# A two-block transformer layer kernel on one core: where the attention half of the output projection stands among the RWKV work

## The chip, the cores and the metric

The kernel runs on one core of a Trainium2 chip. A core has a matmul engine (TensorE, PE in the profile, with PEld for its weight loads), a vector engine (VectorE, DVE), a scalar engine (ScalarE, ACT), a general engine (GpSimd, POOL) and a queue that only issues DMAs (SyncE, SP). Each runs its own list of instructions in order; they wait for one another through semaphores. The metric is the time of one execution on the device in microseconds (us).

## The reference, cut to what matters

Two blocks run one after the other on 512 tokens of width 1024. The first is the one that is changed:

```
h = rms_norm(x, g_mix); proj = h @ w_in
mla_out = rms_norm(mla_group(...), g_mla_out)       # 8 heads, 512 columns
rw_out  = rwkv7_group(feat, ...)                    # 8 heads of 64, 512 columns
x = x + concatenate([mla_out, rw_out]) @ w_o        # the output projection
x = x + hier_moe(rms_norm(x, g_ffn), ...)           # router, 32 experts
```

`rwkv7_group` is a recurrence over the tokens: per head a 64x64 state is decayed, changed by one rank and read at each token:

```
sa = einsum('bhvk,bhk->bhv', state, -kk_t)
state = state * d_t + sa * b_t + v_t * k_t
y_t = einsum('bhvk,bhk->bhv', state, r_t)
```

The output projection needs `mla_out` for the first four of its eight slices of 128 inputs and `rw_out` for the other four. Since `mla_out` is there before the recurrence starts, the first half of the product (the "latent half") can be computed and added to x while the recurrence is worked on.

## The kernel before

Everything is laid out with features on the 128 partitions and the 512 tokens along a row, so a tile of one feature block is 128x512 in fp32. TensorE writes into eight PSUM banks of 128x512. Which result goes to which bank is set by a list of job names (`job_names`): job number n uses bank n mod 8, and a job may start to write only when the reader of the job eight places earlier has emptied the bank (`emptied`). `filled` waits for the writer, `taken` for the reader.

The RWKV group goes in four blocks c = 0 to 3 of 128 features (two heads each). A block is worked on in two lists of parts:

- `rwkv_prepare(c)`: `rows` (the low-rank products for decay, a and gate on TensorE, L695, L697, L701; tanh on ScalarE; the running sum over 64 tokens and more on VectorE; the transpose of v on TensorE, L827), `root` (the sum of squares for kk, L707; its root and the exponentials on ScalarE; eight products on VectorE), `bonus` (L712), `turned` (three transposes, L827), `blocks` (the 64x64 products within chunks of 64 tokens, L727, masked on VectorE), `keyed` (L739), and then the inverse of a triangular 64x64 matrix per head and chunk. It is built in five levels n = 2, 4, 8, 16, 32: `cross` multiplies the two factors (L835), VectorE masks the product into XX; `grow` multiplies XX with them twice (jobs `iy` and `iz`, L835), and VectorE adds the two to TI and TT. At the end `read` (L765).
- `rwkv_scan(c)`: eight `step` and `state` parts, one for each chunk of 64 tokens (L780 to L810, with the copy of `US` on VectorE, L1232, between `step` and `state` and the update of the state behind it), then the norm of the result.

`rwkv_order` writes the order out: the preparation of block 0 stands alone; that of block c+1 is interleaved with the scan of block c, one part of each by turns; the scan of block 3 stands alone. All engines walk through the same order, each with its own function (`rwkv_pe`, `rwkv_dve`, `rwkv_act`).

`latent_half(pe, m, ks)` is the latent half of output block m (m = 0 to 7, 128 outputs each): four products of 128x128 weights with H, 128x512, into the bank of job `wp{m}`. Each fp32 product is two instructions on TensorE, so a half is eight matmul records (L503). VectorE then adds the bank to X (`add_latent_half`). Two output blocks belong to each c: 2c and 2c+1. Their weights are loaded long before: the last two loads are issued by SP just as the RWKV work starts (L2284, L2285), followed by one DMA that clears `sorted_x`, 8.7 MB, for a later stage (L2286).

In the kernel before, products 0 and 1 of half 2c stand in `rows` behind the gate's product, products 2 and 3 in `root` behind L707, and all four of half 2c+1 in `bonus` behind L712. VectorE adds 2c at the end of `root` and 2c+1 at the end of `bonus`.

Of the kernel before, what the change touches and what calls it, by code (L numbers as in the profile page):

```python
# [104 lines left out]


LEVELS = (2, 4, 8, 16, 32)
PRODUCTS = {"abT": ("AT", "BT"), "ab": ("BT", "AT"), "ak": ("KT", "AT"), "br": ("BT", "RT"), "kr": ("KT", "RT")}


def rwkv_prepare(c):

    for part in ("rows", "root", "bonus", "turned", "blocks", "keyed"):
        yield part, c, 0
    for lev in LEVELS:
        yield "cross", c, lev
# [27 lines left out]

def rwkv_jobs(part, c, n):

    return {"rows": [f"ru{c}", f"ra{c}", f"rg{c}", f"wp{2 * c}", f"rt{c}_v"], "root": [f"rkk{c}"], "bonus": [f"rb{c}", f"wp{2 * c + 1}"],
            "turned": [f"rt{c}_{x}" for x in "bka"], "blocks": [f"m{x}{c}_{hh}" for x in PRODUCTS for hh in range(2)],
            "keyed": [f"rwk{c}"], "cross": [f"ix{c}_{n}"], "grow": [f"iy{c}_{n}"] + ([f"iz{c}_{n}"] if n != 32 else []),
            "read": [f"rta{c}_{pp}" for pp in range(2)],  # L150
            "step": [f"cu{c}_{n}", f"cy{c}_{n}"] + ([f"cs{c}_{n}"] if n < NCH - 1 else []), "state": [],
            "mean": [f"gm{c}"], "spread": [f"gv{c}"], "output": []}[part]
# [58 lines left out]
def build(nc, ts_, out):  # L211
# [40 lines left out]
    with ExitStack() as ctx:  # L252
# [128 lines left out]
        def bank_of(job):  # L381
            return bank[JOB[job][1] % 8]
# [3 lines left out]
        def tt(o, a, b, op):  # L386
            return V.tensor_tensor(o, a, b, op)  # L387
# [107 lines left out]
        def latent_half(pe, m, ks):  # L495

            w = out_weights(pe, m, True)
            if ks[0] == 0:
                pe.e.wait_ge(*pe.emptied(f"wp{m}"))
                if m == 0:  # L500
                    pe.e.wait_ge(*pe.nth("mla_out", 4))
            for k in ks:
                i = mm(bank_of(f"wp{m}")[:, :], w[:, k, :], H[:, k, :], start=k == 0, stop=k == 3)  # L503
            if ks[-1] == 3:
                i.then_inc(pe.fills(f"wp{m}"), 1)
# [181 lines left out]
        def rwkv_pe(pe, part, c, n):  # L687
            e, q = pe.e, c % 2
            if part == "rows":
# [9 lines left out]
                if c == 0:  # L699
                    pe.e.wait_ge(*pe.nth("gl_in", 1))  # L700
                mm(bank_of(f"rg{c}")[:, :], par(w1, W1, "g2", c * P, P), RAW[:, 13, 1:513], start=True, stop=True).then_inc(pe.fills(f"rg{c}"), 1)  # L701
                latent_half(pe, 2 * c, range(0, 2))
                turn_feature(pe, c, "v", RAW[:, 8 + c, 1:513])
            elif part == "root":
                pe.e.wait_ge(*pe.emptied(f"rkk{c}"))
                pe.e.wait_ge(*pe.nth("kksq", c + 1))
                mm(bank_of(f"rkk{c}")[:, :], cc("blk64"), W["SQ"], start=True, stop=True).then_inc(pe.fills(f"rkk{c}"), 1)  # L707
                latent_half(pe, 2 * c, range(2, 4))
            elif part == "bonus":
                pe.e.wait_ge(*pe.emptied(f"rb{c}"))  # L710
                pe.e.wait_ge(*pe.nth("rkr", c + 1))
                mm(bank_of(f"rb{c}")[:, :], cc("blk64"), W["YB"], start=True, stop=True).then_inc(pe.fills(f"rb{c}"), 1)  # L712
                latent_half(pe, 2 * c + 1, range(4))
            elif part == "turned":
                pe.e.wait_ge(*pe.nth("hats", c + 1))
                for x, src in (("b", W["BH"]), ("k", W["KH"]), ("a", W["AT"])):
# [29 lines left out]
            elif part == "grow":  # L746
# [6 lines left out]
                if n != 32:  # L753
                    pe.e.wait_ge(*pe.emptied(f"iz{c}_{n}"))
                    i = block_products(bank_of(f"iz{c}_{n}"), W["XX"], W["TT"])
                    i.then_inc(pe.fills(f"iz{c}_{n}"), 1)
            elif part == "read":
                for pp in range(2):
                    pe.e.wait_ge(*pe.emptied(f"rta{c}_{pp}"))
                pe.e.wait_ge(*pe.taken(f"rt{c}_a"))  # L760
                pe.e.wait_ge(*pe.taken(f"iy{c}_32"))
                for i_ in range(NT):
                    for hh in range(2):
                        for pp, tp in enumerate(halves_):
                            i = mm(bank_of(f"rta{c}_{pp}")[halves_[hh], 64 * i_:64 * i_ + 64], W["TKA"][tp, fe(hh, i_)],  # L765
                                   W[f"TI{q}"][tp, blk(hh, i_)], start=True, stop=True)
                            if i_ == NT - 1 and hh == 1:
                                i.then_inc(pe.fills(f"rta{c}_{pp}"), 1)
            elif part == "step":
                i_, pp = n // 2, n % 2  # L770
                tp = halves_[pp]
                pe.e.wait_ge(*pe.emptied(f"cu{c}_{n}"))
                ps = bank_of(f"cu{c}_{n}")
                if n == 0:
                    pe.e.wait_ge(*pe.taken(f"rwk{c}"))
                else:
                    pe.e.wait_ge(*pe.taken(f"rta{c}_0"))
                    pe.e.wait_ge(*pe.taken(f"rta{c}_1"))
                    pe.e.wait_ge(*pe.taken(f"cs{c}_{n - 1}"))
                    mm(ps[tp, 0:P], W[f"RD{q}"][:, tk(n)], W["ST"], start=True, stop=True)  # L780
                for hh in range(2):
                    i = mm(ps[tp, halves_[hh]], W[f"TI{q}"][tp, blk(hh, i_)], W[f"KV{q}"][tp, fe(hh, i_)],
                           start=n == 0, stop=True, skip_group_check=True)
                i.then_inc(pe.fills(f"cu{c}_{n}"), 1)
                pe.e.wait_ge(*pe.emptied(f"cy{c}_{n}"))
                py = bank_of(f"cy{c}_{n}")
                if n:
                    mm(py[:, 0:64], W["ST"], W[f"RT{q}"][:, tk(n)], start=True, stop=True)
                for hh in range(2):
                    mm(py[halves_[hh], 0:64], W[f"TKV{q}"][tp, fe(hh, i_)], W[f"MR{q}"][tp, blk(hh, i_)],  # L790
                       start=n == 0, stop=True, skip_group_check=True)
                if n < NCH - 1:
                    pe.e.wait_ge(*pe.emptied(f"cs{c}_{n}"))
                    ps = bank_of(f"cs{c}_{n}")
                    for hh in range(2):
                        mm(ps[halves_[hh], 0:64], W[f"TKK{q}"][tp, fe(hh, i_)], W[f"TKV{q}"][tp, fe(hh, i_)],
                           start=True, stop=True, skip_group_check=True)
            elif part == "state":
                i_, pp = n // 2, n % 2
                tp = halves_[pp]  # L800
                pe.e.wait_ge(*pe.taken(f"cu{c}_{n}"))
                if n < NCH - 1:
                    ps = bank_of(f"cs{c}_{n}")
                    for hh in range(2):
                        i = mm(ps[halves_[hh], 0:64], W[f"TKB{q}"][tp, fe(hh, i_)], W["US"][tp, halves_[hh]],
                               start=False, stop=True, skip_group_check=True)
                    i.then_inc(pe.fills(f"cs{c}_{n}"), 1)
                py = bank_of(f"cy{c}_{n}")
                for hh in range(2):
                    i = mm(py[halves_[hh], 0:64], W["US"][tp, halves_[hh]], W[f"MB{q}"][tp, blk(hh, i_)],  # L810
                           start=False, stop=True, skip_group_check=True)
                i.then_inc(pe.fills(f"cy{c}_{n}"), 1)
            elif part == "mean":
                pe.e.wait_ge(*pe.emptied(f"gm{c}"))
                pe.e.wait_ge(*pe.taken(f"cy{c}_{NCH - 1}"))
                mm(bank_of(f"gm{c}")[:, :], cc("blk64"), W["YS"], start=True, stop=True).then_inc(pe.fills(f"gm{c}"), 1)
            elif part == "spread":
                pe.e.wait_ge(*pe.emptied(f"gv{c}"))
                pe.e.wait_ge(*pe.nth("gnsq", c + 1))
                mm(bank_of(f"gv{c}")[:, :], cc("blk64"), W["GS"], start=True, stop=True).then_inc(pe.fills(f"gv{c}"), 1)  # L820
# [332 lines left out]
        def add_latent_half(dv, m):  # L1153

            dv.e.wait_ge(*dv.filled(f"wp{m}"))
            tt(X[:, m, :], X[:, m, :], bank_of(f"wp{m}")[:, :], ALU.add).then_inc(dv.takes(f"wp{m}"), 1)

        def rwkv_dve(dv, part, c, n):
# [20 lines left out]
            elif part == "root":  # L1179
# [9 lines left out]
                tt(c64(w["BH"]), c64(w["BT"]), dc, ALU.mult).then_inc(dv.chained(), 1)  # L1189
                tt(c64(w["KH"]), c64(w["KT"]), dc, ALU.mult).then_inc(dv.tells("hats"), 1)  # L1190
                V.tensor_copy(w[f"DC{q}"], c64(w["EL"])[:, :, 63]).then_inc(dv.chained(), 1)
                add_latent_half(dv, 2 * c)
            elif part == "bonus":
                dv.e.wait_ge(*dv.filled(f"rb{c}"))
                tt(w[f"BON{q}"], bank_of(f"rb{c}")[:, :], v_, ALU.mult).then_inc(dv.takes(f"rb{c}"), 1)
                add_latent_half(dv, 2 * c + 1)
            elif part == "blocks":
                def masked(x, o, mask, hh):

# [18 lines left out]
            elif part == "cross":  # L1218
                dv.e.wait_ge(*dv.filled(f"ix{c}_{n}"))
                tt(c64(w["XX"]), c64(bank_of(f"ix{c}_{n}")[:, :]), over(f"lev{n}", NCH), ALU.mult).then_inc(dv.takes(f"ix{c}_{n}"), 1)  # L1220
            elif part == "grow":
                dv.e.wait_ge(*dv.nth("tinv", c + 1)) if n == 2 else dv.e.wait_ge(*dv.taken(f"iy{c}_{n // 2}"))
                dv.e.wait_ge(*dv.filled(f"iy{c}_{n}"))
# [1331 lines left out]
```

## Time and profile before

| | |
|---|---|
| median of 3 runs | 2639.8 us (2637.98 to 2640.9) |
| the profiled execution | 2640.59 us |
| its span (first to last instruction) | 2638.8 us |
| RWKV, block 0 prepared alone | about 288 to 348 us |
| blocks 1, 2, 3 prepared beside the scans of 0, 1, 2 | about 348 to 410, 410 to 471, 471 to 533 us |
| scan of block 3 alone | about 533 to 563 us |
| rest of the output projection (L631) | from 563 us |

The profile gives for each engine when it is busy and, for an instruction before which its engine sat idle, what released it. A matmul record's length is partly modelled: records overlap, so the pace of a row of matmuls is read from their starts. "Issue" as a releaser means that the engine waited for nothing the profile shows. PEclk is the TensorE clock that was granted, 1.00 for 2.4 GHz and 0.50 for 1.2 GHz.

### The profile page before, as it was taken

Reading aid. Unit: us, or ns where it says so; the run is one execution under the profiler, and the core shown is the slowest. Engines: PE = TensorE matmul, PEld = TensorE weight load, DVE = VectorE, ACT = ScalarE, POOL = GpSimd, SP = SyncE. Lnnn points to the kernel's source line nnn. Section 1 sums busy time; section 2 is a strip of 40 time slices with the busy share of each in tenths; the row PEclk is TensorE's granted clock in tenths of the full one; section 3 lists DMA queues with packets and bytes.
Section 4 is the critical chain, followed back from the end, with each engine's and each line's share of the span. In section 5 each row is a group of like instructions: output and inputs, shape, how many; then the busy total and the mean of one; then the engine's idle time right before and its main releaser. Section 6 shows DMA issues by size and latency. Waiting matters only on the chain.

```text
span 2638.8 us, 31519 instructions
## 1 busy us (share of the span) xinstructions
PE 2372.0 (90%) x12362; PEld 1666.6 (63%) x12362; DVE 1110.6 (42%) x1933; ACT 734.5 (28%) x1148; POOL 653.7 (25%) x284
## 2 busy tenths in 40 slices
PE   7989678886778759989999999998988999999998
PEld 2334356544223228656887888886764888888887
DVE  2365555522110132375226666403165534677610
ACT  2333312211111112433223333212343323333321
POOL 0000000001000013321444444443321344444443
PEclk9999888876888869999999999999999999999999
DMA  5101600034999842211332333222220233333322
GB/s 190 43 29 33 136 22 2 2 146 159 379 412 408 360 151 88 72 48 42 97 98 92 96 96 98 91 92 84 88 64 24 85 98 90 96 96 98 101 79 89
DMA packets 80459, 301.86 MB, mean 114 GB/s; under 512 B 6944, under 2 KB 7328, under 8 KB 79808
## 3 DMA queue, kind: packets, MB, share of 16 engines
q1 hardware_dynamic: 72864, 277.96, 31.1%
q10 hardware_dynamic: 5152, 13.58, 1.3%
q0 software_dynamic: 2304, 8.39, 0.9%
q8 instruction: 96, 1.57, 0.3%
q14 instruction: 43, 0.35, 0.0%
HBM read 283.85 MB, written 24.97 MB: 117 GB/s over the span
## 4 chain that ended last, share of the span: by engine, by line
PE 79%; DMA 8%; DVE 6%; issue 3%; ACT 3%; POOL 0%; SPq 0%; DVEq 0%; ACTq 0%; another core or an unknown queue 0%; POOLq 0%
PE bank L1739 12%; PE bank L1740 12%; PE bank L1741 12%; DMA arena<-in_stream 5%; PE bank L528 5%; PE bank L1413 3%; PE bank L1876 3%; PE bank L1877 3%; PE bank L1875 3%; DVE arena L387 2%; PE bank L1724 2%; PE bank L1726 2%; PE bank L1725 2%; PE bank L835 2%; DVE arena L393 2%
## 5 line engine op out<-in xcount | busy, mean ns | idle before, releaser
L1484 POOL TENSOR_TENSOR ring_low<-ring,W_high 128x1024 fp32r<-128x1024 f32 x264 | 638.1, 2417 | 1032.7 <-ACT W_high L397 1032.7
L1739 PE MATMUL bank<-H_high,W_high 128*128 128x512 f32 x1408 | 556.6, 395 | 10.7 <-ACT arena L397 5.5
L1741 PE MATMUL bank<-H_high,ring_low 128*128 128x512 f32 x1408 | 550.4, 391 | 0.0
L1740 PE MATMUL bank<-H_low,W_high 128*128 128x512 f32 x1408 | 550.3, 391 | 0.0
L397 ACT ACTIVATE W_high<-ring 128x1024 fp32r<-128x1024 f32 x264 | 279.6, 1060 | 907.7 <-PE bank L1741 557.5
L1739 PEld LDWEIGHTS bank<-H_high,W_high 128*128 128x128 f32 x1408 | 265.3, 188 | 80.9 <-issue 18.5
L1741 PEld LDWEIGHTS bank<-H_high,ring_low 128*128 128x128 f32 x1408 | 265.6, 189 | 56.2
L1740 PEld LDWEIGHTS bank<-H_low,W_high 128*128 128x128 f32 x1408 | 265.7, 189 | 55.7 <-issue 1.4
L393 DVE SCALAR_TENSOR_TENSOR arena<-arena,bank 128x512 f32<-128x512 f32 (+2 forms) x116 | 55.6, 482 | 478.0 <-ACT arena L401 261.5
L397 ACT ACTIVATE arena<-bank 128x512 f32<-128x512 f32 (+4 forms) x231 | 104.9, 469 | 461.6 <-PE bank L810 112.7
L1468 POOL DMA_INDIRECT sorted_x<-arena x8 | 7.8, 978 | 633.6 <-DVE arena L387 631.4
L393 DVE SCALAR_TENSOR_TENSOR arena<-arena 128x512 f32<-128x512 f32 (+4 forms) x63 | 120.2, 1908 | 99.4 <-ACT arena L401 98.8
L1876 PE MATMUL bank<-arena_split,W_high 128*128 128x512 f32 x352 | 138.7, 394 | 0.0
L387 DVE TENSOR_TENSOR arena<-arena 128x512 f32<-128x512 f32 (+5 forms) x159 | 132.4, 838 | 13.0 <-ACT arena L401 9.8
L1877 PE MATMUL bank<-arena_split,ring_low 128*128 128x512 f32 x352 | 137.5, 391 | 0.0
L1875 PE MATMUL bank<-arena_split,W_high 128*128 128x512 f32 x352 | 137.4, 390 | 0.0
L528 PE MATMUL bank<-H,ring 128*128 128x512 f32 (+1 forms) x288 | 133.1, 608 | 2.3 <-DVE H L393 2.3
L401 ACT ACTIVATE arena<-arena 128x512 f32<-128x512 f32 (+2 forms) x180 | 107.2, 618 | 96.2 <-DVE arena L2155 38.6
L393 DVE SCALAR_TENSOR_TENSOR X<-bank,X 128x512 f32<-128x512 f32 x32 | 22.1, 691 | 233.6 <-PE bank L1877 219.1
L393 DVE SCALAR_TENSOR_TENSOR arena<-arena,p 128x512 f32<-128x512 f32 x104 | 102.0, 981 | 40.8 <-ACT arena L401 39.0
L1394 PE MATMUL bank<-arena 128*64 128x512 f32 x512 | 115.2, 602 | 1.4 <-DVE arena L1370 1.4
L1413 PE MATMUL bank<-arena 128*64 128x512 f32 x256 | 85.4, 829 | 28.4 <-DMA arena<-in_stream 26.3
(228 smaller groups left out, 2999.1 us busy)
## 6 DMA issues: line engine op xcount, KB each, us to landing
ring<-in_stream SPq DMA_DIRECT2D x289, 512.0 KB, 3.5
arena<-in_stream SPq DMA_DIRECT2D x32, 2048.0 KB, 13.6
arena<-in_stream SPq DMA_DIRECT2D x32, 1024.0 KB, 10.7
sorted_x<-in_zero_row SPq DMA_DIRECT2D x1, 8704.0 KB, 47.9
arena<-sorted_x SPq DMA_DIRECT2D x17, 512.0 KB, 15.9
sorted_y<-arena ACTq DMA_DIRECT2D x16, 512.0 KB, 7.0
X<-in_x SPq DMA_DIRECT2D x1, 2048.0 KB, 9.0
out<-X ACTq DMA_DIRECT2D x8, 256.0 KB, 2.9
```

What stands on the lines that cost most here:

```text
L387: return V.tensor_tensor(o, a, b, op)
L393: return V.scalar_tensor_tensor(out=o, in0=a, scalar=s, in1=b, op0=op0, op1=op1)
L397: return S.activation(o, i, f)
L528: i = mm(o, w[:, k, 0:32] if m == 3 else w[:, k, :], H[:, k, :], start=k == 0, stop=k == KD - 1)
L1413: i = mm(pss[n][64 * x:64 * x + 64, :], HIDT[:, k, 64 * x:64 * x + 64], DOWN[:, 2 * x + k, 512 * n:512 * n + 512], start=k == 0, stop=k == 1)
L1484: G.tensor_tensor(ring_low[:, slot, :], ring[:, slot, :], W_high[:, s % 2, :].bitcast(F32), ALU.subtract).then_inc(po.tells("w_split"), 1)
L1739: mm(ps[:, :], wh[:, k, :], H_high[:, k, :], start=k == 0, stop=False)
L1740: mm(ps[:, :], wh[:, k, :], H_low[:, k, :], start=False, stop=False)
L1741: i = mm(ps[:, :], wl[:, k, :], H_high[:, k, :], start=False, stop=k == KD - 1)
L1875: mm(ps[:, :], wh[:, t_ % TPS, :], high, start=k == 0, stop=False)
L1876: mm(ps[:, :], wh[:, t_ % TPS, :], low, start=False, stop=False)
L1877: i = mm(ps[:, :], wl[:, t_ % TPS, :], high, start=False, stop=k == KF - 1)
```

## The change

`LATENT_AT = (2, 8)` is new. The half of output block 2c is now computed whole at the end of `grow` of level 2, behind the products `iy` and `iz`, and that of block 2c+1 at the end of `grow` of level 8. VectorE adds them in `cross` of the next level (4 and 16), behind the mask of XX. The three old places are empty. The jobs' names move in the list with them, so many jobs between get another bank; the number of instructions, what they compute and the DMAs are the same.

```diff
+LATENT_AT = (2, 8)
@@ def rwkv_jobs
-    return {"rows": [f"ru{c}", f"ra{c}", f"rg{c}", f"wp{2 * c}", f"rt{c}_v"], "root": [f"rkk{c}"], "bonus": [f"rb{c}", f"wp{2 * c + 1}"],
+    return {"rows": [f"ru{c}", f"ra{c}", f"rg{c}", f"rt{c}_v"], "root": [f"rkk{c}"], "bonus": [f"rb{c}"],
...
-            "keyed": [f"rwk{c}"], "cross": [f"ix{c}_{n}"], "grow": [f"iy{c}_{n}"] + ([f"iz{c}_{n}"] if n != 32 else []),
+            "keyed": [f"rwk{c}"], "cross": [f"ix{c}_{n}"], "grow": [f"iy{c}_{n}"] + ([f"iz{c}_{n}"] if n != 32 else []) + ([f"wp{2 * c + LATENT_AT.index(n)}"] if n in LATENT_AT else []),
@@ def rwkv_pe: rows, root, bonus
-                latent_half(pe, 2 * c, range(0, 2))
...
-                latent_half(pe, 2 * c, range(2, 4))
...
-                latent_half(pe, 2 * c + 1, range(4))
@@ def rwkv_pe: grow
                     i.then_inc(pe.fills(f"iz{c}_{n}"), 1)
+                if n in LATENT_AT:
+                    latent_half(pe, 2 * c + LATENT_AT.index(n), range(4))
@@ def rwkv_dve: root, bonus
-                add_latent_half(dv, 2 * c)
...
-                add_latent_half(dv, 2 * c + 1)
@@ def rwkv_dve: cross
+                if n // 2 in LATENT_AT:
+                    add_latent_half(dv, 2 * c + LATENT_AT.index(n // 2))
```

Line numbers of the changed kernel differ a little: L503 becomes L504, L712 becomes L711, L387 becomes L388; L780 to L835 stay. In the orders below a product is one row, not two records.

TensorE, first places, where block 1 is prepared beside the scan of block 0: L707 is `root`, L780 to L796 are `step`, L805 and L810 are `state`, L712 is `bonus`. Before:

```order
L707 MATMUL bank<-arena,cst 128x512
L503 MATMUL bank<-H,ring 128x512 x2
L780 MATMUL bank<-arena 64x128
L782 MATMUL bank<-arena 64x64 x2
L788 MATMUL bank<-arena 128x64
L790 MATMUL bank<-arena 64x64 x2
L796 MATMUL bank<-arena 64x64 x2
L805 MATMUL bank<-arena 64x64 x2
L810 MATMUL bank<-arena 64x64 x2
L712 MATMUL bank<-arena,cst 128x512
L503 MATMUL bank<-H,ring 128x512 x4
L780 MATMUL bank<-arena 64x128
```

The same place now:

```order
L707 MATMUL bank<-arena,cst 128x512
L780 MATMUL bank<-arena 64x128
L782 MATMUL bank<-arena 64x64 x2
L788 MATMUL bank<-arena 128x64
L790 MATMUL bank<-arena 64x64 x2
L796 MATMUL bank<-arena 64x64 x2
L805 MATMUL bank<-arena 64x64 x2
L810 MATMUL bank<-arena 64x64 x2
L711 MATMUL bank<-arena,cst 128x512
L780 MATMUL bank<-arena 64x128
```

`step` 2 (the last row) now follows `bonus` directly, and `step` 1 follows `root`.

TensorE, second place: level 2 of block 1's inverse, whose `iy` and `iz` are the row of 32 at L835, with `state` 5 and level 4's `cross` (16 at L835) behind it. Before:

```order
L796 MATMUL bank<-arena 64x64 x2
L835 MATMUL bank<-arena 64x64 x32
L805 MATMUL bank<-arena 64x64 x2
L810 MATMUL bank<-arena 64x64 x2
L835 MATMUL bank<-arena 64x64 x16
```

The same place now:

```order
L796 MATMUL bank<-arena 64x64 x2
L835 MATMUL bank<-arena 64x64 x32
L504 MATMUL bank<-H,ring 128x512 x4
L805 MATMUL bank<-arena 64x64 x2
L810 MATMUL bank<-arena 64x64 x2
L835 MATMUL bank<-arena 64x64 x16
```

A whole latent half now stands ahead of the state's products and of the next `cross`; level 8 looks the same.

TensorE, third place, block 0, where nothing stands beside the inverse. Before, from the transposes (L827) on:

```order
L827 MATMUL bank<-cst,arena 128x128 x12
L727 MATMUL bank<-arena 64x64 x80
L739 MATMUL bank<-arena 64x64 x16
L835 MATMUL bank<-arena 64x64 x224
L765 MATMUL bank<-arena 64x64 x16
```

And now:

```order
L827 MATMUL bank<-cst,arena 128x128 x12
L725 MATMUL bank<-arena 64x64 x80
L737 MATMUL bank<-arena 64x64 x16
L835 MATMUL bank<-arena 64x64 x48
L504 MATMUL bank<-H,ring 128x512 x4
L835 MATMUL bank<-arena 64x64 x96
L504 MATMUL bank<-H,ring 128x512 x4
L835 MATMUL bank<-arena 64x64 x80
L765 MATMUL bank<-arena 64x64 x16
```

The two halves cut the inverse's run of 224 products behind level 2 (48) and behind level 8 (96 more).

## Rows read from the trace of the kernel before

**Rows 1.** Stages: length, busy time of PE, PEld, DVE, ACT, POOL, clock, DMA.

```profile
284.00:349.00 65.00, 40.31 (x719) 30.80 (x718) 31.06 (x57) 13.76 (x23) 0.00 (x0) 0.82 0.71 151
384.00:404.00 20.00, 19.24 (x476) 16.34 (x470) 12.06 (x25) 2.12 (x6) 0.00 (x0) 1.00 0.02 3
```

**Rows 2.** Waits of 349 to 534 us: who for whom, total, times, longest.

```profile
PE bank L796 <- DVE X L387: 14.2, 3, 5.2
DVE X L387 <- PE bank L503: 10.0, 3, 3.4
```

**Rows 3.** Timeline, block 1's `root` and `bonus`: start, length, instruction, idle before.

```profile
358.78 0.69 ACT L401 ACTIVATE arena<-bank,small 128x512 f32<-128x512 f32 x1 [0.29 <-PE bank L707]
...
365.78 0.69 DVE L387 TENSOR_TENSOR X<-X,bank 128x512 f32<-128x512 f32 x1
366.50 0.29 DVE L1232 COPY arena<-bank 64x128 f32<-64x128 f32 x1
366.52 0.48 PE L796 MATMUL bank<-arena 64*64 64x64 f32 x4 [3.78 <-DVE X L387]
366.85 0.48 PE L805 MATMUL bank<-arena 64*64 64x64 f32 x4
367.47 2.07 PE L712 MATMUL bank<-arena,cst 128*128 128x512 f32 x2
369.33 4.29 PE L503 MATMUL bank<-H,ring 128*128 128x512 f32 x8
373.56 0.43 PE L780 MATMUL bank<-arena 128*64 128x128 f32 x2
...
375.27 1.53 PE L827 MATMUL bank<-cst,arena 128*128 128x128 f32 x12
```

**Rows 4.** Timeline, one step and its state at the low clock, scan of block 3.

```profile
534.89 0.66 PE L780 MATMUL bank<-arena 128*64 128x128 f32 x2 [0.44 <-DVE arena L1243]
536.20 0.29 DVE L1232 COPY arena<-bank 64x128 f32<-64x128 f32 x1 [1.46 <-PE bank L782]
537.20 0.42 PE L805 MATMUL bank<-arena 64*64 64x64 f32 x4
```

**Rows 5.** Timeline, one latent half at the full clock, block 0.

```profile
297.13 3.60 PE L503 MATMUL bank<-H,ring 128*128 128x512 f32 x8
```

**Rows 6.** All waits of PE, 384 to 404 us.

```profile
PE bank L780 <- DVE arena L393: 0.4, 2, 0.2
PE bank L805 <- DVE arena L1232: 0.4, 1, 0.4
```

**Rows 7.** Timeline of PE, block 0's products and inverse.

```profile
312.67 1.25 PE L727 MATMUL bank<-arena 64*64 64x64 f32 x35 [6.38 <-issue]
...
322.98 3.82 PE L835 MATMUL bank<-arena 64*64 64x64 f32 x71 [4.29 <-issue]
...
332.61 1.97 PE L835 MATMUL bank<-arena 64*64 64x64 f32 x40 [3.13 <-issue]
335.40 5.08 PE L835 MATMUL bank<-arena 64*64 64x64 f32 x96 [0.83 <-issue]
341.32 3.24 PE L835 MATMUL bank<-arena 64*64 64x64 f32 x96 [0.83 <-issue]
```

**Rows 8.** DMA queues, 303 to 313 us: packets, MB, share of 16 engines.

```profile
q1 hardware_dynamic: 500, 2.05, 99.1%
q8 instruction: 1, 0.02, 0.6%
```

**Rows 9.** Single microseconds, columns as in the first group.

```profile
336.00:337.00 1.00, 1.00 (x24) 1.00 (x23) 0.00 (x0) 0.00 (x0) 0.00 (x0) 0.50 0.19 70
369.00:370.00 1.00, 1.00 (x2) 0.34 (x1) 0.42 (x1) 0.00 (x0) 0.00 (x0) 0.50 0.07 16
371.00:372.00 1.00, 1.00 (x4) 0.46 (x3) 0.00 (x0) 0.00 (x0) 0.00 (x0) 1.00 0.00 0
```

## The prediction

> **What bounds the kernel now.** Only the RWKV stage is touched, so its stages come first (busy time by stage) [rows 1]. Preparing block 0 (284 to 349 us) leaves TensorE and VectorE idle for much of the time. Blocks 1 to 3 take some 62 us each (the table's stages), and where the inverse stands beside the scan (384 to 404 us in block 1) TensorE is busy for 19.24 of 20 us at the full clock, VectorE for 12.06. Everything behind the stage (rest of the projection, norm, router) waits for its end, so what the stage gains or loses is taken over by the whole time.
>
> Second, the waits of blocks 1 to 3 [rows 2] name the old places: TensorE waits three times, 14.2 us in all, at L796 for VectorE's addition to X, and VectorE waits three times, 10.0 us in all, for L503. The timeline of block 1 shows what of this costs time [rows 3]. VectorE ends `root` with the addition (365.78), and only then copies US for `step` 1 (366.50), for which TensorE's `state` (L805, 366.85) waits. The wait of 3.78 us at L796 is a bank wait, but nearly all of it would be there anyway, since `state` needs the copy. Behind `bonus` (L712) the eight records of half 3 keep TensorE from 369.33 to 373.56 [rows 3] while VectorE sits idle for up to 3.4 us [rows 2]: they lie wholly on the path.
>
> Third, the waits of TensorE between 384 and 404 us, all of them: 0.8 us [rows 6]. TensorE sets the pace there. Fourth, block 0 [rows 7]: TensorE pauses for 6.38, 4.29 and 3.13 us with "issue" as the reason, and runs on at 312.67, 322.98 and 332.61.
>
> **What the change removes, blocks 1 to 3.** (a) The addition ahead of the copy: the copy starts at 365.78 instead of 366.50, `state` and `bonus` follow 0.7 us earlier. (b) Half 2c+1 behind `bonus`: 373.56 − 369.33 = 4.2 us in block 1 [rows 3]; VectorE's three waits for it are 10.0 us with 3.4 the longest, so alike [rows 2], and I take 4.2 for each. (c) Half 2c: nothing. Its first two products stand in `rows`, where TensorE then waits for VectorE; its last two stand in the wait at L796. ScalarE's root waited 0.29 us for L707 [rows 3], so nothing there hangs on them either. What (b) gives is not all kept. At 369 us the clock was 0.50 and it was 1.00 only from 371 us, in the midst of the half [rows 9], so `step` 2 and `state` 2 ran at the full clock before and come now while it is low. At the full clock the way from L780 to the transposes behind it takes 375.27 − 373.56 = 1.7 us [rows 3]. At the low one L780 to L805 alone is 537.20 − 534.89 = 2.3 us, and L810 and its end make it 2.7 [rows 4]. That is 1.0 us back. Gain per block 0.7 + 4.2 − 1.0 = 3.9, three blocks **11.7 us**. The bounds: 14.7 us if the clock costs nothing, and about 5 if it stays low through the transposes and `step` 3 as well (some 2 us more per block).
>
> **What it adds, blocks 1 to 3.** A half at the full clock is 3.60 us long [rows 5]; its last record overlaps what follows (records last 0.59 and start 0.43 apart), so it takes 8 x 0.43 = 3.4 us of TensorE. Two halves in each of three blocks stand between `grow`'s products and the state's, in a stretch where TensorE waits for nothing but two times 0.2 us at L780 and once 0.4 [rows 6]. The wait at L780 is for the state's update, which VectorE did behind the two additions of `grow`; with a half ahead of `state` these are over by then, so 0.2 us per block is covered. The 0.4 us at L805 belongs to a part ahead of level 2. Sum 6 x 3.4 − 3 x 0.2 = 20.0, with the rounding kept **20.0 us**, and bounds of 18 (0.4 us covered each time) and 21.5. VectorE's additions, 0.69 us each, now stand behind the masks of levels 4 and 16. Behind them are queued the copy of US (level 4) or the subtraction of the mean (level 16) and then `grow`'s additions, which wait for products that TensorE issues 1 to 2 us later; with 8 of 20 us free on VectorE I cost them at nothing, and they would cost 6 x 0.7 = 4 us if that cover were gone. The new banks: a half's bank is asked for again by the job eight places later, which is a `cross` or `step` of a later part, long after VectorE has added it; no new bank wait is costed.
>
> **Block 0.** Its front loses both halves and both additions, and ScalarE's transposed copy and root come some 1.7 us earlier, but TensorE runs into the first pause anyway. The three pauses are told by their spacing: between the first and the second stand 126 matmul records, between the second and third 127 (71 and 56), each with its weight load, and the restarts are 10.3 and 9.6 us apart [rows 7]. In these 10 us the DMA engines are full with the clearing of `sorted_x` (99.1%), and one packet of 0.02 MB passes on the instruction queue [rows 8]. I read them as TensorE waiting for its next stretch of instructions behind that DMA. Then the restart times are set by the DMA and not by the work: half 0 (eight records, at about 323 us) falls into the stretch before the third restart, and the 3.13 us pause takes it in. Half 1 comes behind the last pause and costs its 3.4 us. Something is given back: the pause before 332.61 was followed by the low clock from 333.6 to 340 us [rows 9], and the run of 96 products took 5.08 us at it and 3.24 at the full clock [rows 7]. With the pause filled, that 1.8 us may go. 3.4 − 1.8 = 1.6, and 0.2 for what sticks out of the pause: **1.8 us**. The bounds: nothing (a further gain from earlier restarts) and 6.9 (neither half hidden, clock as before).
>
> The Trainium skill ("Runtime: NRT & Kernel Launch", section "Instruction fetch mechanics") says that instructions come in blocks of 256, the next fetched while the current one runs, and that this is hidden because dispatch is slower than the fill. The first part agrees with 126 and 127 pairs of records between pauses; the second does not, with 13.8 us of pauses in this trace. By the page nothing would wait for the fetch, no pause would take in half 0, and the term would be its upper bound, 6.9 us.
>
> **Sum.** 20.0 + 1.8 − 11.7 = +10.1 us. Against the profiled execution, 2640.59, that is 2650.7; its time is 0.8 above the median, so 2649.9 on the runs' scale, **2650 us**.
>
> **Rivals.**
>
> *The front is worth more than it looks (same).* The clock penalty does not come, the gain is 14.7, the additions cost 18 to 19, block 0 nothing: +4 us, 2644. For it: the clock rises at a moment that depends on what went before, and block 0's term may be zero. Against: three blocks show the same low clock at the same place. 0.13.
>
> *The half is hidden in the inverse (faster).* The place is the turn from `grow` to the next `cross`: this needs TensorE to wait there for VectorE's additions. In block 0 the 0.83 us waits stand at the other turn, between `cross` and `grow` [rows 7]. With block 0 at nothing, a half would have to cost 1.0 us instead of 3.4: 6 x 1.0 − 11.7 = −5.7, 2634; it is faster from there on down, and no slower from 1.9 us per half. Against: a run of 96 products without a wait contains exactly that turn, and TensorE waits for 0.8 us of 20. 0.05.
>
> *The clock stays low (slower by more).* The old halves were 3.4 us of dense work in the sparse front. Without them the clock may not come back before the 64x64 products of `blocks`. Price: 2 us more per block, and in `blocks` up to 1 more, 2658. For it: 369 to 371 us, and that the scan of block 3, which is sparser, stays at the low clock throughout, as in its step [rows 4]. Against: TensorE is without a long wait from `state` 1 on. 0.12. The Trainium skill ("TensorE: Matmul & The Clock Gate", section "What's actually happening") has the throttled clock as the default and activity as what lifts it, which is why moving dense work out of a sparse stretch speaks against this change; by that rule the time would be this rival's.
>
> *Block 0 hides nothing.* The pauses have another cause and move with the work: 6.9 instead of 1.8, 2655. 0.10.
>
> *It does not do what it says.* The order shows the halves moved and nothing else, so I give this nothing.
>
> **How the numbers follow.** Forecast (+5.5 to +15) 0.60, same 0.13, faster 0.05, low clock 0.12, block 0 0.10. Slower by over 0.2% (5.3 us, about what a measurement of this kernel can tell from no change) is 0.60 + 0.12 + 0.10 = 0.82, within 0.13, faster 0.05. The range reaches to the same-case's 2643 and to the low clock's 2658.
>
> **What would show it.** In the trace after: (1) no wait at L796 for X; L780 right behind L711 in blocks 1 to 3, transposes about 3.9 us earlier against the start of each block. (2) The eight records of L504 on TensorE in the inverse, about 3.4 us each, with no PE wait swallowed; each block about 2.8 us longer (64 to 65 us instead of 62). (3) In block 0 pauses with "issue" at about 312, 322 and, smaller or gone, 332 us; its `read` about 2 us later. (4) The clock at 0.50 under `step` 2. I am wrong if TensorE had idle time in the inverse that the records do not show, or if the additions on VectorE delay the copy of US.

## The result and the profile after

| | before | changed |
|---|---|---|
| median | 2639.5 us (6 runs, 2638.0 to 2641.5) | 2659.9 us (6 runs, 2657.0 to 2661.8) |
| ratio | | 1.0076, 95% interval 1.0063 to 1.0089 |
| span of the profiled execution | 2638.8 us | 2660.0 us |

Every median and ratio here leaves out three executions that took 3969 us or more. Slower, as forecast, but by 20.4 us and not by 10.5, and 1.9 us beyond the range. The two spans differ by 21.2 us. Cut at the first product of each block's `rows` (L695 before, L696 now) and at the first product of the rest of the projection, they differ like this:

| stretch, us | before | changed | difference |
|---|---|---|---|
| start to RWKV | 287.64 | 289.24 | +1.60 |
| block 0 prepared | 60.46 | 60.37 | −0.09 |
| block 1 beside scan 0 | 61.86 | 68.28 | +6.42 |
| block 2 beside scan 1 | 61.50 | 68.29 | +6.79 |
| block 3 beside scan 2, scan 3 | 92.78 | 99.25 | +6.47 |
| the rest, to the end | 2074.56 | 2074.57 | +0.01 |

The first line has nothing to do with the change: in the profiles below RWKV starts between 283.2 and 289.1 us. The rest behind RWKV, which no change here touches, took 2068.0 to 2074.6 us in them. So lengths of blocks tell more than whole spans, and they are used from here on. They are from one profiled execution of each kernel. Blocks 1 to 3 hold the loss, 6.4 to 6.8 us each, where 2.8 was forecast. Block 0 is as long as before, where 1.8 was forecast; but the block 0 of the kernel before, in two more kernels below that share it, took 57.4 and 59.5 us, so 1.8 us cannot be read from it.

Waits in the changed kernel, 350 to 560 us, the answer to [rows 2] (who waits for whom, total us, times, longest):

```profile
DVE arena L388 <- PE bank L835: 34.1, 35, 4.1
...
PE bank L805 <- DVE arena L1232: 31.3, 9, 5.1
```

The waits at L796 for X and of X for L503 are gone. TensorE now waits at `state` (L805) for the copy of US, up to 5.1 us at a time; part of it is the time in which the halves stood. And VectorE waits up to 4.1 us for L835, ahead of the mask of level 16, where it waited 0.5 before: that is a half standing ahead of this `cross`.

The front of block 1, the answer to [rows 3] (start, length, instruction, idle before it):

```profile
367.70 0.29 DVE L1232 COPY arena<-bank 64x128 f32<-64x128 f32 x1
368.05 0.48 PE L805 MATMUL bank<-arena 64*64 64x64 f32 x4 [4.91 <-DVE arena L1232]
...
368.67 2.07 PE L711 MATMUL bank<-arena,cst 128*128 128x512 f32 x2
...
370.68 0.69 PE L780 MATMUL bank<-arena 128*64 128x128 f32 x2
...
373.58 2.82 PE L827 MATMUL bank<-cst,arena 128*128 128x128 f32 x12
...
376.33 0.69 PE L780 MATMUL bank<-arena 128*64 128x128 f32 x2
...
379.05 3.74 PE L725 MATMUL bank<-arena 64*64 64x64 f32 x156
...
382.71 0.43 PE L780 MATMUL bank<-arena 128*64 128x128 f32 x2
...
384.43 1.15 PE L737 MATMUL bank<-arena 64*64 64x64 f32 x32
```

`step` 2 follows L711 directly, as forecast. But from L780 to the transposes it is 373.58 − 370.68 = 2.9 us (1.7 before), the transposes take 2.75 to `step` 3 (1.46 before), `step` 3 to the first product of `blocks` 2.4 (1.4), and these 4.0 to the next step (3.1). The clock was low all the while (single microseconds, columns as in [rows 9]):

```profile
357.00:358.00 1.00, 0.03 (x2) 0.03 (x2) 0.92 (x2) 0.00 (x0) 0.00 (x0) 0.91 0.00 0
358.00:359.00 1.00, 1.00 (x9) 0.88 (x10) 0.44 (x2) 0.27 (x2) 0.00 (x0) 0.50 0.02 8
...
372.00:373.00 1.00, 1.00 (x10) 0.88 (x12) 0.28 (x1) 0.00 (x0) 0.00 (x0) 0.50 0.00 0
377.00:378.00 1.00, 1.00 (x7) 0.88 (x6) 0.29 (x1) 0.04 (x1) 0.00 (x0) 0.50 0.00 0
...
381.00:382.00 1.00, 1.00 (x57) 1.00 (x53) 1.00 (x4) 0.00 (x0) 0.00 (x0) 0.65 0.07 16
382.00:383.00 1.00, 1.00 (x52) 0.83 (x44) 0.87 (x2) 0.00 (x0) 0.00 (x0) 1.00 0.00 0
```

It was at 1.2 GHz from 357.8 to 381.7, nearly 14 us beyond the end of TensorE's wait at 368.05. Before, it was low from 357.1 to 360.5 and from 363.9 to 370.7, and so back some 4 us after that wait had ended at 366.52 [rows 3], [rows 9].

The copy of US gained less than the forecast's 0.7. Counted from the block's first product, it starts at 18.1 us (367.70 − 349.61) and started at 18.4 (366.50 − 348.10). L707 took 2.07 us instead of 1.89, and ScalarE's root behind it started 0.4 us later, at 11.1 us instead of 10.7; the low clock already stood under `state` 0 and L707.

The inverse, level 2 and level 4's `cross`, with VectorE's part:

```profile
390.60 3.70 PE L504 MATMUL bank<-H,ring 128*128 128x512 f32 x8
390.70 0.69 DVE L388 TENSOR_TENSOR arena<-arena,bank 128x512 f32<-128x512 f32 x1 [0.17 <-PE bank L835]
394.23 0.27 PE L805 MATMUL bank<-arena 64*64 64x64 f32 x2
...
395.54 0.43 PE L780 MATMUL bank<-arena 128*64 128x128 f32 x2
395.64 0.69 DVE L388 TENSOR_TENSOR arena<-bank,early 128x512 f32<-128x512 f32 x1 [0.46 <-PE bank L835]
...
396.25 0.68 DVE L388 TENSOR_TENSOR X<-X,bank 128x512 f32<-128x512 f32 x1
...
396.85 0.28 DVE L1232 COPY arena<-bank 64x128 f32<-64x128 f32 x1
```

The half keeps the state's products waiting from 390.60 to 394.23, 3.6 us. The 0.2 us wait at L780 is gone, and the addition to X (396.25) lies between the mask of XX and the copy of US and delays nothing: the copy is over at 397.13, and TensorE comes to the products that need it at 398.67, without a wait. Both as costed.

Block 0, the answer to [rows 7], the same view:

```profile
305.18 3.19 PE L725 MATMUL bank<-arena 64*64 64x64 f32 x140
312.22 0.51 PE L725 MATMUL bank<-arena 64*64 64x64 f32 x18 [3.84 <-issue]
...
316.43 2.58 PE L835 MATMUL bank<-arena 64*64 64x64 f32 x42 [0.88 <-DVE arena L388]
322.23 1.44 PE L835 MATMUL bank<-arena 64*64 64x64 f32 x22 [3.22 <-issue]
323.60 5.42 PE L504 MATMUL bank<-H,ring 128*128 128x512 f32 x8
328.95 1.15 PE L835 MATMUL bank<-arena 64*64 64x64 f32 x32
330.94 2.08 PE L835 MATMUL bank<-arena 64*64 64x64 f32 x64 [0.84 <-issue]
333.22 1.15 PE L835 MATMUL bank<-arena 64*64 64x64 f32 x32 [0.20 <-issue]
335.19 2.08 PE L835 MATMUL bank<-arena 64*64 64x64 f32 x64 [0.83 <-issue]
337.21 3.70 PE L504 MATMUL bank<-H,ring 128*128 128x512 f32 x8
340.84 1.15 PE L835 MATMUL bank<-arena 64*64 64x64 f32 x32
```

The first pause now comes after 140 records of L725 instead of 123 of L727: sixteen records (two halves) moved behind it. The restarts at 312.22 and 322.23 are 10.0 us apart (10.3 before). Of the third pause 0.20 us are left, and the run of `grow` and `cross` behind it is at the full clock.

Two more things in the traces say what the pauses are. Counted from TensorE's first matmul record of the program, they stand ahead of records 811, 937 and 1064 in the kernel before, and ahead of 812, 938 and (the 0.20 us) 1064 in the changed one, though other products stand there. And in the DMA queues of the kernel before, single packets pass on the instruction queue in the microseconds from 310, 320 and 330 us, and none between them:

```profile
q8 instruction: 1, 0.02, 5.8%
...
q8 instruction: 1, 0.02, 5.8%
...
q8 instruction: 1, 0.02, 5.9%
```

They end at 311.23, 321.56 and 331.20 us, and TensorE runs on 1.4 us behind each: 312.67, 322.98 and 332.61 [rows 7]. In the changed kernel the first two end at 310.75 and 320.80, and it runs on at 312.22 and 322.23, again 1.4 to 1.5 us behind.

### The profile page after: what moved, and what is told of

The parts are those of the page before. It is cut to its first block, busy times and chain, and to the rows that moved or that the text cites. A ratio compares the mean times of both kernels' runs of the same rounds, so it can differ in the third digit from the quotient of the medians.

```text
span 2660.0 us, 31519 instructions
## 1 busy us (share of the span) xinstructions
PE 2389.4 (90%) x12362; PEld 1676.4 (63%) x12362; DVE 1109.7 (42%) x1933; ACT 735.0 (28%) x1148; POOL 654.2 (25%) x284
## 4 chain that ended last, share of the span: by engine, by line
PE 80%; DMA 8%; DVE 6%; ACT 3%; issue 3%; POOL 0%; SPq 0%; DVEq 0%; ACTq 0%; another core or an unknown queue 0%; POOLq 0%
PE bank L1739 12%; PE bank L1741 12%; PE bank L1740 12%; DMA arena<-in_stream 5%; PE bank L529 5%; PE bank L1413 3%; PE bank L1876 3%; PE bank L1877 3%; PE bank L1875 3%; DVE arena L388 2%; PE bank L835 2%; PE bank L1724 2%; PE bank L1726 2%; PE bank L1725 2%; ACT arena L402 2%
## 5 line engine op out<-in xcount | busy, mean ns | idle before, releaser
L1739 PE MATMUL bank<-H_high,W_high 128*128 128x512 f32 x1408 | 556.6, 395 | 10.7 <-ACT arena L398 5.5
L1739 PEld LDWEIGHTS bank<-H_high,W_high 128*128 128x128 f32 x1408 | 265.3, 188 | 80.7 <-issue 18.7
L394 DVE SCALAR_TENSOR_TENSOR arena<-arena 128x512 f32<-128x512 f32 (+4 forms) x63 | 120.2, 1908 | 99.3 <-ACT arena L402 98.7
L388 DVE TENSOR_TENSOR arena<-arena 128x512 f32<-128x512 f32 (+5 forms) x159 | 132.4, 838 | 12.5 <-ACT arena L402 9.4
## 6 DMA issues: line engine op xcount, KB each, us to landing
arena<-in_stream SPq DMA_DIRECT2D x32, 2048.0 KB, 13.7
arena<-in_stream SPq DMA_DIRECT2D x32, 1024.0 KB, 10.9
```

The lines of the kernel that those rows point to most:

```text
L394: return V.scalar_tensor_tensor(out=o, in0=a, scalar=s, in1=b, op0=op0, op1=op1)
L1739: mm(ps[:, :], wh[:, k, :], H_high[:, k, :], start=k == 0, stop=False)
```

## The experiments

Two readings had to be told apart for blocks 1 to 3. Theory: the inverse costs what was forecast, and the front's gain is eaten by the low clock, since the half behind `bonus` was what brought the clock back. Rival: the loss comes from the inverse (additions, waits) or from something else in the front. For block 0: the theory of instructions that wait behind the clearing DMA, against a cause that moves with the work. `warm` is four (or fewer) products of weights and H, each 128x512, into a bank that is overwritten at once; nothing reads them, and each kernel with it does that much more work. Every run was compared with the kernel before on the same chip, whose median was 2639.4 to 2640.4 us each time. "Blocks" are the lengths of the four stretches of the table above (block 0, 1, 2, and 3 with scan 3).

| run | median, us | ratio to before, 95% interval | blocks, us |
|---|---|---|---|
| before | 2639.5 | | 60.5, 61.9, 61.5, 92.8 |
| changed | 2659.9 | 1.0063 to 1.0089 | 60.4, 68.3, 68.3, 99.3 |
| e1_block0 | 2642.3 | 1.0000 to 1.0023 | 60.7, 61.8, 61.5, 92.8 |
| e2_behind_bonus | 2658.5 | 1.0062 to 1.0099 | 60.1, 68.4, 68.3, 99.2 |
| e3_in_wait | 2646.7 | 1.0020 to 1.0046 | 60.1, 64.6, 64.7, 96.0 |
| v1_waits | 2626.5 | 0.9948 to 0.9978 | 57.4, 60.7, 61.6, 91.8 |
| e4_only_2c | 2647.1 | 1.0015 to 1.0044 | 59.5, 65.3, 64.9, 95.3 |
| e5_only_2c1 | 2654.7 | 1.0033 to 1.0062 | 64.1, 64.3, 65.8, 95.1 |
| e6_third | 2668.9 | 1.0085 to 1.0119 | 60.2, 71.8, 71.8, 102.8 |
| e7_clear_later | 2626.0 | 0.9924 to 0.9958 | 44.6, 63.0, 63.1, 94.3 |
| v2_warm | 2618.0 | 0.9915 to 0.9957 | 59.5, 55.2, 55.2, 86.2 |
| v3_both | 2600.9 | 0.9848 to 0.9876 | 43.0, 55.2, 55.2, 85.0 |

**Block 0 alone.** In the changed kernel, c = 1 to 3 put back:

```diff
-                if n in LATENT_AT:
+                if n in LATENT_AT and not c:
                     latent_half(pe, 2 * c + LATENT_AT.index(n), range(4))
...
+                if c:
+                    latent_half(pe, 2 * c + 1, range(4))      # bonus; rows and root alike
```

> The change in block 0 alone; blocks 1 to 3 as before. Theory (the pauses of block 0 are waits for instructions behind the clearing DMA; they take in the first half, and the filled pause spares the low clock what the second half costs): block 0 is as long as before within 1 us (60.5 us from the first product of its rows to that of block 1), the kernel 2639 to 2641. Rival (neither half is hidden): 2646.

Block 0 is as long as before within 0.3 us, the others too, and the whole is slower by 0 to 0.23%, 0 to 6 us. The expected 2639 to 2641 us were missed by 1.3. In the five profiles with the changed block 0 it took 60.1 to 60.7 us, in the three with the old one 57.4, 59.5 and 60.5. So the rival's 6.9 us are excluded; whether the change costs nothing there or 1 to 3 us is not.

**More work behind bonus.** In the changed kernel:

```diff
                 ps = bank_of(f"cu{c}_{n}")
+                if n == 2 and c < 3:
+                    warm(ps)
```

> The changed kernel with four more products (weights times H, 128x512) put on TensorE where half 2c+1 stood, behind bonus of blocks 1 to 3, written to the bank of the next step and overwritten there; nothing reads them. Twelve products of work more. Theory (the front lost its dense work, and what is missing of the gain is the low clock under step 2, the transposes, step 3 and blocks): the clock is back at 1.00 about 2 us into these products, and what they take (4.2 us per block) comes back, 1.2 at step 2, 1.3 at the transposes, 1.0 at step 3, up to 1 at blocks: 2658 to 2662 us, no slower than the changed kernel. Rival (the front's gain was lost to something else, the clock matters little): 3 x 4.2 = 12.6 us more, 2672.

Twelve products more, and each block is as long as without them (68.4 against 68.3, 68.3 and 68.3, 99.2 and 99.3). The front of block 1 in this run (L827 is `warm` here, L834 the transposes):

```profile
362.32 2.07 PE L711 MATMUL bank<-arena,cst 128*128 128x512 f32 x2
364.18 4.31 PE L827 MATMUL bank<-H,ring 128*128 128x512 f32 x8
...
370.14 1.53 PE L834 MATMUL bank<-cst,arena 128*128 128x128 f32 x12
```

and its clock:

```profile
364.00:365.00 1.00, 1.00 (x2) 0.34 (x1) 0.57 (x1) 0.00 (x0) 0.00 (x0) 0.50 0.08 16
365.00:366.00 1.00, 1.00 (x3) 0.53 (x2) 0.12 (x1) 0.00 (x0) 0.00 (x0) 0.69 0.00 0
366.00:367.00 1.00, 1.00 (x3) 0.38 (x2) 0.00 (x0) 0.00 (x0) 0.00 (x0) 1.00 0.00 0
```

The clock is at 2.4 GHz by 366, and the transposes are back at 1.53 us. So dense products in this place pay for themselves, and the half behind `bonus`, which the prediction counted as 4.2 us to be gained, did so before the change. The job names, and with them the banks, are those of the changed kernel, in this run and in the next; so the moved banks are not what the front lost by.

**Work in the wait.** In the changed kernel:

```diff
             elif part == "state":
+                if n == 1 and c < 3:
+                    pe.e.wait_ge(*pe.emptied(f"rb{c + 1}"))
+                    warm(bank_of(f"rb{c + 1}"))
                 pe.e.wait_ge(*pe.taken(f"cu{c}_{n}"))
```

> The changed kernel with four more products on TensorE between step 1 and state 1 of blocks 1 to 3, where it waits some 5 us for VectorE anyway; they go to the bank of bonus and are overwritten; nothing reads them. Theory (low clock): the products cost nothing where they stand, the clock is up when bonus comes, and bonus, step 2, the transposes, step 3 and blocks give back 1.0 + 1.2 + 1.3 + 1.0 and part of 1: 4.5 us per block, 2660 - 13.5 = 2646 us. Rival (the clock matters little, or does not rise from this): 2660 or more.

The same twelve products, in TensorE's wait, make the kernel 13.2 us faster (medians 2659.9 and 2646.7). Blocks 1 to 3 are 3.7, 3.6 and 3.2 us shorter, 10.5 in all. The rest of the difference lies outside them: in this profile the part behind RWKV was 6.6 us shorter too, whose cause was not followed. L711 took 1.13 us and the transposes 1.53:

```profile
361.86 6.11 PE L828 MATMUL bank<-H,ring 128*128 128x512 f32 x8
...
368.27 1.13 PE L711 MATMUL bank<-arena,cst 128*128 128x512 f32 x2
...
371.04 1.53 PE L835 MATMUL bank<-cst,arena 128*128 128x128 f32 x12
```

What is left against the kernel before, 2.7, 3.2 and 3.2 us per block, is near what the forecast had (2.8). The clock was the missing term.

**One half at a time.** `LATENT_AT = (2,)` with half 2c+1 and its addition left in `bonus`; and the other way, level 8 alone, with half 2c left in `rows` and `root`.

> Only half 2c is moved (whole, behind level 2's products); half 2c+1 stays behind bonus, with its addition. Theory: in blocks 1 to 3 the half costs its 3.4 us in the inverse, the addition ahead of the copy saves 0.7, and the dense half behind bonus still lifts the clock as before, so 2.6 us per block more (64.3 us instead of 61.6); block 0 hides it. 2647 us. Rival (any half taken out of the front leaves the clock low): 65 us per block and more, 2651.

> Only half 2c+1 is moved (whole, behind level 8's products); half 2c stays in rows and root, with its addition. Theory: in blocks 1 to 3 its place behind bonus saves 4.2 us, but nothing there lifts the clock any more, which takes 4.2 to 4.5 back, and the half costs 3.4 in the inverse: 3.4 to 3.8 us per block more (65.2 us), 2650 us. Rival (the clock is not tied to this half): 4.2 gained, 1 lost, 3.4 paid: 61.8 us per block, 2640.

Half 2c alone (2647.1 us, 2647 expected): 3.4, 3.4 and 2.5 us per block. That is 0.5 above the expectation on average: with nothing in `rows`, L707 met the low clock too (2.07 us instead of the 1.9 and 1.1 of blocks 1 and 2 before). Half 2c+1 alone: 2.4, 4.3 and 2.3 us per block, 3.0 on average, where 3.4 to 3.8 was expected and the rival had 0.2; the transposes took 2.82 us in block 1. The two runs add up to 6.2, the changed kernel has 6.6. Here block 0 is 3.6 us longer, 64.1. Half 0 stood in front of the first pause, so nothing filled the third (2.0 us), and half 1 stood behind it: from this restart to block 1 it was 18.7 us instead of 15.5. The expectation had missed this, and it is a test of block 0's reading that was not planned. In both runs the pauses stand at the same counts, ahead of records 811 and 938, then 1064 (half 2c+1 alone) or 1191 (half 2c alone, 1.6 us).

**A third set in the inverse.** In the changed kernel, c = 1 to 3:

```diff
                 pe.e.wait_ge(*pe.emptied(f"ix{c}_{n}"))
+                if c and n == 8:
+                    warm(bank_of(f"ix{c}_{n}"))
```

> The changed kernel with four more products (weights times H, 128x512) in the inverse of blocks 1 to 3, ahead of level 8's cross, written to its bank and overwritten; nothing reads them. Theory (TensorE sets the pace of the inverse beside the scan, so a half costs its whole issue time there): 3.4 us per block more than the changed kernel, 71.7 us instead of 68.3, 2670 us. Rival (part of the cost of the two halves was VectorE's additions or a wait, TensorE has slack): under 2 us per block, 2665 or less.

3.6, 3.5 and 3.6 us more per block. No addition on VectorE comes with these, so a half's price in the inverse (3.4 us) is TensorE's alone, and whole: TensorE has no slack there.

**The clearing later.** In the kernel before:

```diff
-            e.dma_start(sorted_x[0:ROWS + P, :], ...).then_inc(ev("rows_cleared"), 16)
+            for i_, (a_, b_) in enumerate(((0, 768), (768, 1472), (1472, ROWS + P))):
+                sp.e.wait_ge(*sp.nth("rw_out", i_ + 1))
+                e.dma_start(sorted_x[a_:b_, :], ...).then_inc(ev("rows_cleared"), 16)
```

> The kernel before with the clearing of sorted_x cut into three parts, issued when the output of RWKV block 0, 1 and 2 is there, instead of whole at the start of RWKV. Each part (about 15 us) then runs beside a stretch in which TensorE has few instructions. Theory (the three pauses of block 0 are waits for instructions behind this DMA): they vanish, 13.8 us, and with them part of the low clock, about 2 us; block 0 takes 44 to 47 us instead of 60.5, 2624 us. Rival (the pauses have another cause): they stay, 2640 us.

Block 0 fell from 60.5 to 44.6 us, and the kernel by 14.4 us (2640.4 on this chip). Waits of TensorE from 288 to 340 us, the three longest and the last but one:

```profile
PE bank L805 <- DVE arena L1232: 3.4, 1, 3.4
PE bank L835 <- issue: 3.3, 4, 0.8
PE bank L827 <- DVE arena L387: 2.0, 1, 2.0
...
PE bank L727 <- issue: 0.4, 1, 0.4
```

The three pauses are gone but for 0.4 us ahead of record 811; the 3.4 us at L805 belong to block 1, and the 0.8 us ones are those between `cross` and `grow`. So the pauses come from this DMA. That TensorE waits in them for its next instructions rests on the equal counts and on the packets of the instruction queue, 1.4 us ahead of each restart. Blocks 1 and 2 are 1.2 and 1.6 us longer. In block 1 this is not the new DMAs, of which the first was issued at 392.6 us, at its end; the clock was at 1.2 GHz for 13.7 us of its front instead of 10.2. Why it fell otherwise was not followed.

**The halves in TensorE's waits.** In the kernel before, blocks 1 to 3: half 2c whole between `step` 0 and `state` 0, half 2c+1 whole between `step` 1 and `state` 1, the additions at the start of `root` and of `bonus`.

```diff
+                if n < 2 and c < 3:                      # end of step
+                    latent_half(pe, 2 * c + 2 + n, range(4))
```

> The kernel before with the halves of blocks 1 to 3 moved into TensorE's two waits: half 2c between step 0 and state 0, half 2c+1 between step 1 and state 1, each whole; VectorE adds 2c at the start of root and 2c+1 at the start of bonus, where it waits too. Block 0 as before. Theory (TensorE waits 3.4 and 3.8 us there and a half takes 3.4; work there also holds the clock up): per block the half behind bonus goes (4.2), the addition ahead of the copy (0.7) and bonus runs at the full clock (1.0): 3 x 5.9 = 17.7 us less, 2622 us. Rival (the clock falls all the same, or the halves stick out of the waits): 10 us less or fewer, 2630 and up.

9.8 us faster by the ratio (13.6 by the medians), not 17.7. The profiled execution, one of the longer ones (2634.3 us), had 60.7, 61.6 and 91.8 us for blocks 1 to 3, only 2.1 less than before in all; 3.1 of its gain lay in block 0, whose work was not changed. TensorE still waited 2.78 us ahead of `state` 1, and the clock fell there all the same.

```profile
364.18 0.33 PE L810 MATMUL bank<-arena 64*64 64x64 f32 x4 [2.78 <-DVE arena L1243]
...
364.66 2.08 PE L714 MATMUL bank<-arena,cst 128*128 128x512 f32 x2
...
369.56 2.82 PE L832 MATMUL bank<-cst,arena 128*128 128x128 f32 x12
```

The runs of this kernel lie in two groups, 2624.4 to 2626.5 and 2630.6 to 2635.7. The mean clock over the run was 0.942 to 0.946 in the first and 0.939 to 0.944 in the second; that the clock makes the difference is likely, but there is no profile of the first group to show it.

**Two products more.** v1 with `warm` of two products in what was left of that wait:

> The kernel with the halves in TensorE's two waits (v1), and two more products (weights times H, 128x512, overwritten, read by nothing) behind the half that stands ahead of state 1, where TensorE still waited 2.8 us and the clock then fell. Theory (a shorter wait keeps the clock up through bonus, step 2, the transposes, step 3 and blocks): 4.5 to 5.5 us per block less than v1 where v1 lost the clock: blocks of 56 us instead of 61, 2622 us or less, with less spread. Rival (the clock falls for another reason): as v1, 2626 to 2635.

Blocks of 55.2 us, 6.7 and 6.4 less than before, and the last stretch 6.6 less; 21.4 us less by the medians. The wait ahead of `state` 1 was 1.05 us. One of the runs took 2638.2 us, at a mean clock of 0.90 instead of 0.95, and is not explained. From 350 to 380 us of the profiled one:

```profile
350.00:380.00 30.00, 27.64 (x425) 18.02 (x425) 21.33 (x49) 8.03 (x17) 0.00 (x0) 1.00 0.01 2
```

The clock did not leave 2.4 GHz there, nor until 511.9 us, in the last scan. With the clearing in three parts as well:

> v2 with the clearing of sorted_x in three parts as in e7. Theory: both gains add up, since they lie in different blocks: 15 us less than v2, 2605 us. Rival (the parts of the clearing now meet the dense stretches of shorter blocks and bring pauses there): 2610 to 2620.

2600.9 us, 4 less than expected, 1.4% less than before, and 59 less than the changed kernel. Blocks 0 and 1 keep both gains (43.0 and 55.2). It is the fastest kernel here; six of its products serve only the clock.

## Why the prediction was wrong

*What bounds the stage.* Right: TensorE sets the pace of the inverse, VectorE and ScalarE have room.

*The price in the inverse, 20.0 us.* Right. From the first product of `keyed` to the end of block 1 it was 409.96 − 383.27 = 26.7 us before and is 417.89 − 384.43 = 33.5: 6.8 us for two halves, 6.7 forecast. The third set gave 3.5 each.

*The additions at nothing, no new bank wait.* Right; see the timeline of level 4, and the third set, which has no additions and costs the same.

*The gain in the front, 11.7 us.* This is the step that failed, by its term "that is 1.0 us back" per block. From the first product of `rows` to `keyed` it was 383.27 − 348.10 = 35.2 us and is 384.43 − 349.61 = 34.8. The gain is 0.35 us, and 0.0 and 0.4 in blocks 2 and 3, where 3.9 each were forecast: 0.8 in all instead of 11.7. What was gained in block 1 is the half, 4.2, the copy 0.3 earlier (0.7 forecast; the low clock under L707 took the rest), and a wait of 0.3 for VectorE ahead of `keyed`, 4.8 in all. What came back is 0.15 under L711, 1.2 under `step` 2, 1.3 under the transposes, 1.0 under `step` 3 and 0.9 under `blocks`: 4.5. The sum charged 1.0 for `step` 2 and nothing for what stands behind it, where 3.2 us were lost. I had assumed that the clock would return as long after the wait as before, with `step` 2, `state` 2 and the transposes in the place of the dense half. It did not return until 381.7, when the products of `blocks` had run for 3 us. The rival "the clock stays low" was the right mechanism; it had a chance of 0.12 and a price of 2.7 us per block beyond the forecast instead of the 3.6 that came, and with the price right the forecast would have been 2650 + 10.9 = 2661. That only two rows of the clock in block 1 were weighed was the mistake: the rows of scan 3, where such small products with waits between them stay at 0.50 (from 531.2 us to the end of RWKV at 564), were cited as the rival's support and not used for the sum. The Trainium skill ("TensorE: Matmul & The Clock Gate", section "What's actually happening") says that the throttled clock is the default and activity lifts it. The trace agrees in the direction: with the dense products gone the clock was low for 23.9 us of block 1's front instead of 10.2. But that TensorE was busy, as the profile counts it, did not lift it between 368.05 and 381.7.

*Block 0, 1.8 us.* The mechanism was right: the pauses come from the clearing DMA and stand at fixed counts, half 0 ran at 323.60 and left 0.20 us of the third pause, half 1 (337.21, 3.70 us) cost its time, and the run behind the third pause was at the full clock. The low clock behind the third pause began at 333.2 us in the trace of before, and not at 333.6. The size is not settled: −0.1 in the changed kernel, +0.3 in the run with block 0 alone, with 3 us between profiles of the same block. One claim went too far, that the restarts are set by the DMA and not by the work. Counted from its issue (289.27 and 290.86 us) the first two come at 23.4 and 33.7 us before and at 21.4 and 31.4 now. The rival "block 0 hides nothing" falls with these lengths, and with the clearing moved. Where the page "Runtime: NRT & Kernel Launch" of the Trainium skill calls the fetch hidden (section "Instruction fetch mechanics"), the measurement decides: with the DMA engines full it was not, and block 0 was 16 us shorter without this DMA.

*The other rivals.* "The front is worth more" asked for a clock that costs nothing; it cost more. "The half is hidden in the inverse" falls with the third set of products.

## What to carry to other kernels

Before dense matmuls are moved out of a sparse stretch of TensorE, read the granted clock behind them: they may be what keeps the next stretch at full speed, and then they cost nothing where they stand. The place for movable dense work is a wait of TensorE. It was free there, and it held the clock for what follows if enough of the wait was filled (1.05 us left in v2, and not with 2.78 left in v1); a stretch in which TensorE is busy charges the full price. And an idle time with "issue" that comes every so many instructions beside a full DMA is worth a look at which DMA it is: it may be movable.

## What the runs showed of the hardware that was not expected

- A row of small matmuls did not bring the clock back for 13.6 us: in the changed kernel it stayed at 1.2 GHz from 357.8 to 381.7 us, though TensorE was busy without a wait from 368.05. Eight records of 128x512 behind `bonus` were followed by 2.4 GHz 1.4 us after their start, before (369.33 and 370.7) and with more work there (364.18 and 365.6); the eight that stood in the wait took 4.8 us to it (361.86 and 366.7).
- A wait of 2.78 us was followed by the low clock in one profiled execution of v1; in that of v2, with the wait cut to 1.05 us, it was not.
- Twelve added products of 128x512 took 0 us in one place, made blocks 1 to 3 10.5 us shorter in another, and 10.6 longer in a third.
- One DMA of 8.7 MB cost the kernel 14 us (2640.4 and 2626.0) at a time when nothing waited for its bytes. TensorE stood still ahead of records 811, 937 and 1064 and ran on 1.4 us behind the end of a packet on the instruction queue.
